# Which blocks share a group of transposes and value products: one head group, or both in turn

**Profiler page.** One profiled execution on the slowest core, in us unless ns is written; L12 is line 12 of the kernel. 1 busy time (PEld: TensorE's weight loads), 2 busy tenths in 40 slices (PEclk: granted clock), 3 DMA queues, 4 the chain that ended last, 5 costly groups with the idle time before them and its releaser, 6 DMA issues. The chain is left out here.

```text
span 268.8 us, 5091 instructions; the slowest of 8 cores (264.9 to 268.8 us)
## 1 busy us (share of the span) xinstructions
PE 249.5 (93%) x1796; PEld 218.2 (81%) x1796; DVE 199.2 (74%) x397; ACT 155.8 (58%) x487; POOL 144.9 (54%) x167
## 2 busy tenths in 40 slices
PE   8579999998999999998999998985997999999995
PEld 3379998995878998998899998974876877668975
DVE  0359869613869999969997999999899686683352
ACT  4445987365356368658889365668955474463020
POOL 2196574735999012847552573751599866855000
PEclk9957999999999999999999999999799799999999
DMA  5999108052002550090440834999000005000002
GB/s 151 294 330 346 65 4 245 20 197 101 1 2 77 182 212 1 5 304 6 160 157 2 219 101 77 223 224 350 39 4 0 0 2 217 18 2 0 4 0 78
DMA packets 16555, 29.70 MB, mean 111 GB/s; under 512 B 1169, under 2 KB 13329, under 8 KB 15506
## 3 DMA queue, kind: packets, MB, share of 16 engines
q1 hardware_dynamic: 16528, 29.38, 35.6%
q10 hardware_dynamic: 2, 0.00, 0.0%
HBM read 28.86 MB, written 0.52 MB: 109 GB/s over the span
## 5 line engine op out<-in xcount | busy, mean ns | idle before, releaser
L701 POOL TENSOR_TENSOR w_low<-w_raw,w_high 128x512 fp32r<-128x512 f32 (+1 forms) x36 | 53.7, 1492 | 13.7 <-DVE w_high L1002 9.9
L1279 PE MATMUL ps<-w_high,ht_parts 128*128 128x256 f32 (+1 forms) x384 | 52.0, 290 | 0.0
L1279 PEld LDWEIGHTS ps<-w_high,ht_parts 128*128 128x128 f32 x384 | 48.4, 197 | 0.1
L1051 DVE TENSOR_SCALAR_CACHE_REDUCE selmask<-score,topk_state 128x1024 bf16<-128x1024 f32 x33 | 44.0, 1334 | 0.9
L668 POOL TENSOR_SCALAR ssq<-ssq 128x1 f32<-128x1 f32 (+2 forms) x24 | 10.3, 431 | 39.9 <-ACT va L801 30.7
L767 ACT ACTIVATE junk<-ps 128x64 bf16<-128x64 f32 (+2 forms) x74 | 16.9, 247 | 22.6 <-PE ps L1279 21.8
L1279 PE MATMUL ps<-w_low,ht_parts 128*128 128x256 f32 (+1 forms) x192 | 27.4, 287 | 0.2 <-POOL w_low L701 0.2
L1279 PEld LDWEIGHTS ps<-w_low,ht_parts 128*128 128x128 f32 x192 | 25.1, 198 | 0.5 <-POOL w_low L701 0.5
L978 ACT ACTIVATE attention<-ps 128x512 f32<-128x512 f32 (+2 forms) x29 | 15.9, 562 | 11.5 <-PE ps L1447 11.5
L669 POOL TENSOR_TENSOR ssq<-ssq,minus_half 128x1 f32<-128x1 f32 (+2 forms) x24 | 20.7, 864 | 2.5
L1279 PE MATMUL ps<-w_high,hq_parts 128*128 128x256 f32 (+1 forms) x160 | 21.6, 288 | 0.2 <-ACT nat L840 0.2
(11 more groups left out here) (195 smaller groups left out, 570.7 us busy)
## 6 DMA issues: line engine op xcount, KB each, us to landing
w_raw<-in_w_chunks SPq DMA_DIRECT2D x16, 1024.0 KB, 8.0
x_in<-in_x SPq DMA_DIRECT2D x8, 512.0 KB, 12.8
attention<-in_lines SPq DMA_DIRECT2D x8, 256.0 KB, 7.9
w<-in_w_cmp SPq DMA_DIRECT2D x1, 1024.0 KB, 5.9
wo_raw<-in_w_chunks SPq DMA_DIRECT2D x1, 1024.0 KB, 6.8
w_raw<-in_w_narrow SPq DMA_DIRECT2D x1, 896.0 KB, 10.1
attention<-in_lines SPq DMA_DIRECT2D x4, 192.0 KB, 7.6
x_in<-in_xq SPq DMA_DIRECT2D x1, 512.0 KB, 11.1
```

The lines of the kernel that those rows point to most:

```text
L701: nc.gpsimd.tensor_tensor(lo.bitcast(F32R), raw, hi, ALU.subtract).then_inc(s_wlo_pool, 1)
L1051: link(nc.vector.tensor_scalar(selmask[:, :], score, at, start, op, ALU.add, accum_out=into))
L1279: last = mm(bank[:, 0:w.shape[1]], h.bitcast(F32R), w, start=begin, stop=end)
```

**Timings so far.**

- time, median of 3 runs: 269.79 us (269.52 to 270.05)
- span of the profiled execution, slowest core: 268.8 us (all cores 264.9 to 268.8)
- TensorE (PE) busy: 249.5 us, 93%
- VectorE (DVE) busy: 199.2 us, 74%
- ScalarE (ACT) busy: 155.8 us, 58%
- GpSimd (POOL) busy: 144.9 us, 54%
- value products (line 1459), first and last start: 192.8 and 259.2 us
- VectorE busy from 200 to 205 us: 4.89 of 5 us
- TensorE busy from 210 to 247 us: 37.00 of 37 us

**Reference program.**

```python
# mixer A
logits = jnp.einsum('bqgrd,bqkgd->bqgrk', qa, k_sel) * ATTN_SCALE
p = masked_softmax(logits + bias, (dist >= 0)[:, :, None, None, :])
o = jnp.einsum('bqgrk,bqkgd->bqgrd', p, v_sel)
# mixer B
o_c = jnp.einsum('bqgrc,bcgd->bqgrd', p_c, v_c)
o_s = jnp.einsum('bqgrn,bqgnd->bqgrd', p_s, v_sel)
o_w = jnp.einsum('bqgrs,bsgd->bqgrd', p_w, vw)
o = gb[..., 0:1] * o_c + gb[..., 1:2] * o_s + gb[..., 2:3] * o_w
# layer
y = jnp.concatenate([o_a * silu(z_a), o_b * silu(z_b)], axis=-1)
x = x + y @ w_out[l]
```

**Change tried.** Two jobs that differ only in their head group now stand next to each other in the list of jobs, in every branch and row. Their blocks are put into the groups in turn: block 0 of g = 0, block 0 of g = 1, block 1 of g = 0 and so on, four at a time. A group no longer holds blocks of two different branches or rows, and a pair of c jobs is a group of two. There are 33 groups before and after. ATTENTION is the same text; its numbers now mean other jobs (12 to 23) and other groups. A transpose group waits until the jobs that begin in it are scaled.

```diff
-        jobs += [(br, r, g) for r in reversed(range(top)) for g in range(NG) for br in "cs"]
+        jobs += [(br, r, g) for r in reversed(range(top)) for br in "cs" for g in range(NG)]
...
-        blocks = [(n, b) for n, job in enumerate(jobs) for b in range(-(-job_width(job) // P))]
+
+        def blocks_of(n):
+            return [(n, b) for b in range(-(-job_width(jobs[n]) // P))]
+
         chunks = []
-        for block in blocks:
-            if not chunks or len(chunks[-1]) == 4 or block[0] >= chunks[-1][0][0] + 2:
-                chunks.append([])
-            chunks[-1].append(block)
+        for n in range(0, N_JOBS, NG):
+            both = [block for pair in zip(blocks_of(n), blocks_of(n + 1)) for block in pair]
+            chunks += [both[at:at + 4] for at in range(0, len(both), 4)]
         last_chunk = {b[0]: k for k, c in enumerate(chunks) for b in c}
```

**Estimate beforehand.** The prediction took TensorE to bound the kernel almost wholly from about 207 us to the end. It summed -5.8 + 1.5 + 1.5 + 0.5 = -2.3 us, giving 267.5 us, with a range of 264.3 to 270.3 us.

**After the run.** Slower: a run takes 0.78% more time than it did.

The kernel with the change takes 272.08 us (median of 5, 270.89 to 272.82) beside 270.05 us for the kernel before (269.52 to 270.52): ratio 1.0078, 95% interval 1.005 to 1.0106. It is slower by about 2.1 us, where 2.3 us less were forecast.

The account below looks back on a forecast made before the run.

Parts of the forecast that it names:

- TensorE's busy time behind that point: From about 207 us on, about a dozen groups of products take 0.60 instead of 1.02 us: about 5.8 us less in all.
- that point comes later: Near 207 us: the first transposes also need job 1 scaled, so VectorE arrives about 1.5 us later where TensorE waits.
- wait at group 23: Transpose group 23 now needs job 25, scaled on VectorE only after copying group 22: 1.5 us of new wait.
- other standstill of TensorE behind that point: After about 207 us: with TensorE faster, other engines come last more often, about 0.5 us.
- TensorE bounds the end of the kernel: From about 207 us on the chain of waits lies almost wholly on TensorE, so taking work from it shortens the kernel.
- products for different head groups run at the same time: Value products writing different PSUM halves overlap: eight instructions take 0.60 us with both head groups, 1.02 us with one.
- what the products save ahead of the scan: Product savings before TensorE waits for VectorE at 207 us only lengthen that wait; no size given.
- the price taken for a scaling: VectorE's scaling of job 25 ahead of group 23 was taken as 0.81 us, plus a copy and a reciprocal.
- The way to the other side: Idle time near 207 us and before group 23 keeps TensorE's clock low longer: 271 us; slower by over 0.2% had chance 0.15.
- counter-terms: Losses set against the saving: 1.5 us near 207 us, 1.5 us before group 23, 0.5 us for other engines coming last.

**Why the prediction was wrong.**

The main cause of the slowdown is that a group of transposes which holds blocks of two jobs cannot start before both are scaled, and that the order of events left no time for the second. Two places carry it: the first group of all, and the first group of the two widest jobs of mixer A (24 and 25), which is group 23. With the first pair of jobs kept apart, and all else as in the change, the kernel fell from 1.0078 to 0.9999 of the time before; with jobs 24 and 25 kept apart it fell to 0.9983; with these two pairs and the pair of the group at 200 us (jobs 4 and 5) apart, to 0.9897. With all blocks in turn, but the first group and one scaling moved in the order of events, it took 0.988.

The sum of the prediction beside the profiled executions, slowest core. TensorE goes on behind the selection's scan at 207.14 us before and at 210.99 us after:

| term | forecast, us | measured, us |
|---|---|---|
| TensorE's busy time behind that point (58.29 before, 51.19 after) | -5.8 | -7.10 |
| that point comes later | +1.5 | +3.85 |
| wait at group 23 | +1.5 | +3.37 |
| other standstill of TensorE behind that point | +0.5 | +1.38 |
| sum | -2.3 | +1.50, the difference of the spans |

Point by point:

- That TensorE bounds the end of the kernel was right for the kernel before, and stopped being right with the change. TensorE was busy for all of 210 to 247 us before and for 31.4 of these 37 us after. A sum that subtracts a saving from the critical engine holds only as long as that engine stays critical; the 0.5 us put down for other engines coming last was 1.4 us.
- That products for different head groups run at the same time, 0.60 us instead of 1.02 us for a group of eight, was right: 0.59 us after for all full groups but the last in the chain from 207 us on. The gain was even larger than forecast. The Trainium skill says the same on the page "TensorE: Matmul & The Clock Gate", Part 3: matmuls whose outputs lie in different column groups run in the array together. The trace agrees, with 0.59 against 1.02 us.
- The wait at the first group, which now needs a job that GpSimd scales, was forecast as 1.5 us of delay for VectorE. This term was mis-sized: the scan starts 3.2 us later, counted from the first c logits (22.5 against 19.2 us, median of the cores). The wait itself grew by 1.8 us, from 1.78 to 3.54 us, as the trace of the kernel before implied: there the group had started at 187.01 us, and GpSimd scaled the second job until 188.64 us. Behind it the granted clock from 190 to 195 us was 0.59 instead of 0.86, and the next logits reached VectorE 2.6 us later. The rest comes behind that: the group at 200 us also needs a job that GpSimd scales, TensorE waits 1.86 us for it, and VectorE then waits 1.08 us. This group was not looked at: only the first group and group 23 were asked which job they need last, and each of the 33 had to be. Where the first wait is gone it costs little: with the first pair alone kept apart the scan started 19.5 us after the first c logits, with the pair of this group apart as well 18.9 us, before the change 19.2 us. The scan itself took 3.35 us instead of 2.69 us on the slowest core, and no term stood for that; the last part tells what it goes with.
- That what the products save ahead of the scan gains nothing was right. That it lengthens the wait behind the scan was not: this wait fell from 1.41 to 0.94 us, as TensorE had already stood still at the new waits.
- The wait at group 23 was forecast as 1.5 us; it was 3.37 us on the slowest core and 2.8 us as the median of the cores, and undoing it was worth 2.6 us. The estimate summed a copy, a reciprocal and a scaling as if VectorE were free when TensorE was done with group 22, at 233.47 us. It was not. Until 234.37 us it was in the scaling of job 24, held up by GpSimd, and then it read the logits of job 26 (0.94 us), which stand ahead of the copy in the order of events. In the timeline of after, VectorE from 230 us on:

```profile
230.53 1.27 POOL L703 TENSOR_TENSOR wo_parts<-wo_raw,wo_parts 128x512 fp32r<-128x512 f32 x1
...
230.67 1.27 DVE L544 TENSOR_SCALAR soft_last<-soft_last,rsum,gateT 128x256 f32<-128x256 f32 x1
...
231.87 0.68 DVE L1171 COPY attention<-ps 128x512 f32<-128x512 f32 x1
...
232.56 1.27 POOL L703 TENSOR_TENSOR wo_parts<-wo_raw,wo_parts 128x512 fp32r<-128x512 f32 x1
...
232.65 1.72 DVE L542 TENSOR_SCALAR attention<-attention,rsum 128x1024 f32<-128x1024 f32 x1
...
234.29 0.94 DVE L1163 CUSTOM_DVE_ANT_0 attention<-ps,attention 128x768 f32<-128x768 f32 x1
...
235.17 0.68 DVE L1171 COPY attention<-ps 128x512 f32<-128x512 f32 x1
...
235.96 0.78 DVE L542 TENSOR_SCALAR attention<-attention,rsum 128x1024 f32<-128x1024 f32 x1
```

  VectorE works without a gap. The scaling of job 24 takes 1.72 us, that of job 25, alike in shape, 0.78 us. The first began 0.09 us after a subtraction on GpSimd and ended 0.54 us after it, as if held until GpSimd was done. The same holds for the small scaling at 230.67 us, 1.27 us for 256 columns. The Trainium skill, "SBUF — State Buffer", Who interferes with whom, describes an exclusive lock on a port pair that the two engines share: the one that issues first has it for its whole instruction, and the other is blocked. The trace agrees, with 1.72 against 0.78 us. So the price taken for a scaling, 0.81 us, was that of one without GpSimd beside it.
- The way to the other side that was named, with 271 us, had both waits at full size, a longer idle time near 207 us, and the lower clock for longer behind it and group 23. The waits did come at full size, and at 272.08 us the time came near, but the clock was lost elsewhere: behind the point where TensorE goes on after the scan the mean granted clock was 0.97 in both kernels, while from the first c logits to the scan it fell from 0.91 to 0.78.

The sum was thus wrong in its counter-terms, not in its gain: the waits at the first group and at group 23, together forecast at 3.0 us, were worth 4.7 us when undone one at a time, and with the one at 200 us undone as well, 4.9 us. The kernel without these waits is 1.0% faster than before, with the fast products left in all other groups.

What stays open: why the new order of jobs and group borders alone, with no blocks in turn, makes the kernel 0.4% faster; and how much the wait at 200 us and the longer scan cost by themselves, since neither was undone alone.

**What to carry to other kernels.**

Where engines follow one written order, regrouping work changes what each group waits for even if the order is left as it is: for each group, ask which of its inputs is ready last, who makes it, and what stands behind the group in the queue. A wait at the head of a queue is paid by everything behind it, and again at the lower clock. When the critical engine gets faster, count how much later than it the next engine is already running, and move the producer ahead in the order together with the regrouping: here that turned 0.8% slower into 1.2% faster (two executions).

**What the runs showed of the hardware.**

Products for the two halves of the PSUM partitions overlap even if they don't stand next to each other in the program. In the kernel before, the group with two blocks of job 23 (values vs, g = 1) and then two of job 24 (va, g = 0) had its instructions start in turn, 10 ns apart (four of the eight):

```profile
240.41 0.32 PE L1459 MATMUL ps<-attention,vs 128*64 128x128 f32 x1
240.42 0.32 PE L1459 MATMUL ps<-attention,va 128*64 128x128 f32 x1
240.57 0.27 PE L1459 MATMUL ps<-attention,vs 128*64 128x128 f32 x1
240.58 0.27 PE L1459 MATMUL ps<-attention,va 128*64 128x128 f32 x1
```

The eight took 0.60 us, so a group needs blocks of both head groups, but not in turn. Nor does the overlap show in the duration of an instruction, whose median is 272 ns before and after: it shows only in the starts.

The same scan (1024 columns) took 2.69 us on some cores and 3.35 us on others: in the profiled execution of the kernel before on five and three of the cores, with the change on all eight 3.35 us. Which of the two it is goes with the GpSimd instruction that began just before it. First the kernel before, then the change:

```profile
203.79 0.69 POOL L697 CAST w_high<-w_raw 128x512 fp32r<-128x512 f32 x1
...
203.93 2.69 DVE L1094 TENSOR_TENSOR_SCAN causal<-selmask 128x1024 f32<-128x1024 bf16 x1
...
204.55 3.14 POOL L701 TENSOR_TENSOR w_low<-w_raw,w_high 128x512 fp32r<-128x512 f32 x1
...
206.99 1.33 POOL L703 TENSOR_TENSOR w_low<-w_raw,w_high 128x512 fp32r<-128x512 f32 x1
...
207.11 3.35 DVE L1096 TENSOR_TENSOR_SCAN causal<-selmask 128x1024 f32<-128x1024 bf16 x1
```

Behind a cast of 0.69 us the scan took 2.69 us, behind a subtraction of 1.33 us it took 3.35 us. On all 64 cores of the eight profiled executions it began 0.12 to 0.15 us after the start of such an instruction and ended 2.14 to 2.16 us after its end. It goes the other way too: the subtraction that began during the scan, at 204.55 us, took 3.14 us instead of about 1.3 us. No run moved GpSimd's work to test this.
